# Splitting the sparse branch's weights on ScalarE and VectorE in place of GpSimd, with its first steps in another order

## The chip, the cores and the metric

The kernel runs on the 8 cores of one Trainium2 chip. Each core computes one block of 128 query positions (of 1024) of a decoder layer, and the cores do not exchange data. All run the same program on other inputs. The metric is the device time in microseconds of the slowest core, so a change counts only as far as the last core gets done earlier.

## The reference, cut to what matters

```python
h = _rms(x, ln_mix_g)
proj = h @ w_in                        # 16 pieces: queries, keys, values, gates of three mixers
o_gla = _gla(...)                      # chunked linear attention
o_sb  = _stick_breaking(sq, sk, sv)    # 4 heads of 128, log-sigmoid sums over all later keys
o_nsa = _nsa(nq, ...)                  # 8 heads of 64: compressed + 8 selected blocks + window of 512
merged = sigmoid(g_a) * (o_gla @ w_br_gla) + sigmoid(g_b) * (o_sb @ w_br_sb) + sigmoid(g_c) * (o_nsa @ w_br_nsa)
x = x + merged @ w_out
x = x + square(relu(_rms(x, ln_mlp_g) @ w_up)) @ w_down
```

In `_nsa` each head makes three softmaxes. The compressed one comes first, since the sum of its probabilities over the heads chooses the key blocks of the selected one (`top_k`, here by counting the larger scores). Everything is float32 in the reference.

## The kernel before, in words

**Products with weights.** Float32 precision is made from two halves of fewer bits. A weight slot is 128 partitions x 1024 numbers (256 rows of a matrix by 512 columns, 512 KB); it is loaded by a DMA from the SP queue into a stage buffer, its high part is made by a cast (`high`, line 267 on ScalarE and VectorE, line 265 on GpSimd, where it is a multiplication by one), its low part by a subtraction stage - high (`low`, line 279). A `product_unit` (line 302) is then six matmuls of 128x128 by 128x512: wh·hH, wh·hL, wl·hH for each half of the slot. Three pairs of buffers for high and low parts (wh, wl) turn round in the first half of the kernel, seven from the slot `late` on. A stage buffer is given back to the SP queue when the low part has been made; a pair when TensorE has used it (`w_used`).

**Stages.** (1) Projection of keys, values and decays; (2) linear attention and compression; (3) the sparse branch (`sparse_attention`), (4) the stick-breaking branch (`stick_breaking`), (5) merge and MLP. Stages 3 to 5 lie in one block of code, so each engine goes from one to the next by itself. The order of the work on every engine is written out by hand, step by step.

**The sparse branch.** There are 17 units (N = 17): unit 0 is the compressed softmax of all heads ("cmp"), then for each pair of heads two windows ("win", 640 keys) and two selections ("slc", 1024 keys). Steps 0 to 18 are a pipeline. In step s TensorE makes the scores of unit s, then some product units of other projections that are laid between (`steps[s]`; the value projection SV, then SQ and two slices of the gates), then the first transposes of the probabilities of unit s - 1 (`turn`), the products with the values of unit s - 2 (`values`), and the rest of the transposes. VectorE adds the bias table to the scores of unit s and takes the maximum (`front`), finishes the row sums of unit s - 1 (`factor`) and adds the output of unit s - 2 (`add_output`). ScalarE copies the transposes out and takes the exponential of unit s. In step 1 VectorE first finishes unit 0 (`cmp_normal`, lines 1669 to 1675), in step 2 it chooses the blocks (`choose`, lines 1681 to 1691), whose penalties ("pen") TensorE turns in step 3.

**Who makes the parts here.** GpSimd goes through the slots in their order: for the six value slots that are left (numbered 2 to 7 here, where 0 and 1 were split before) it makes the high and the low part, for the 17 later ones (8 to 24) the low part alone, whose high part ScalarE makes at the end of its steps 9 to 18 (`highs`).

**The stick-breaking branch.** Its steps are a pipeline too: TensorE makes scores two steps ahead, ScalarE takes abs, exp and log, VectorE makes the softplus and its two parts (lines 1892 to 1904), TensorE sums them over the keys in bank R (`sums`, `others`), VectorE subtracts the sum (`argument`, line 1909). Its output bank is the bank of the sparse branch's turned output, so it may be zeroed (`zero(OUT)`, line 1816) only once both parts of that output, oNH on ScalarE and oNL on VectorE (line 1921), have been read out (`sparse_low`).

## Time and profile before

| | us |
|---|---|
| median of three runs | 534.65 (534.29 to 551.81) |
| the profiled execution: its own time | 533.82 |
| its slowest core, from first to last instruction | 532.0 |
| its fastest core | 528.8 |

| Engine | busy us | share of the span |
|---|---|---|
| TensorE matmul | 510.3 | 96% |
| VectorE | 345.2 | 65% |
| ScalarE | 305.7 | 57% |
| GpSimd | 109.1 | 21% |

The profile is that of core 7, the slowest with core 4. TensorE is busy nearly all the time, so the kernel's time is TensorE's work plus the few places in which it waits, and plus what a lower clock costs it. On core 7 the sparse branch runs from 236.4 to 358.3 us, the stick-breaking branch from there to about 400 us.

### The profile page before, as it was taken

The page shows a single profiled execution, that of the slowest core. Times are in us where ns is not written, and L with a number is a line of the kernel's source. Part 1 is how long each engine was busy: PE and PEld are TensorE (multiplying, and loading weights), DVE is VectorE, ACT ScalarE, POOL GpSimd, SP SyncE. Part 2 cuts the span into 40 slices and gives each one's busy share as a digit, 9 for nine tenths or more (in the row PEclk, how much of TensorE's full clock was granted, in tenths as well). Part 3 has the DMA queues.
Part 4 walks back from the last instruction along what each step waited for, and adds up shares of the span by engine and source line. Part 5 has one row for each costly group of instructions (what it writes and reads, how often), then busy time and mean ns, then how long its engine had stood idle before and what let it go on. Part 6 is the DMA issues. An engine that isn't in the chain of part 4 may idle for free.

```text
span 532.0 us, 6958 instructions; the slowest of 8 cores (528.8 to 532.0 us)
## 1 busy us (share of the span) xinstructions
PE 510.3 (96%) x2613; PEld 420.1 (79%) x2613; DVE 345.2 (65%) x439; ACT 305.7 (57%) x442; POOL 109.1 (21%) x56
## 2 busy tenths in 40 slices
PE   2999999999999999988999999998989999999997
PEld 2998876677887888766888888886878677788886
DVE  3956799534133903927453465629788899998893
ACT  4925896645110233322253457796998678988881
POOL 1000000000000936654453017982000000000000
PEclk9999999999999999999999999999999999999999
DMA  7970745979330521223052218868979999999931
GB/s 217 328 225 4 171 178 158 290 202 261 128 107 14 149 79 45 99 76 143 1 157 80 81 39 250 276 193 263 333 231 304 343 336 330 337 337 326 335 116 41
DMA packets 30893, 100.89 MB, mean 190 GB/s; under 512 B 5819, under 2 KB 6331, under 8 KB 30860
## 3 DMA queue, kind: packets, MB, share of 16 engines
q1 hardware_dynamic: 30860, 100.45, 59.5%
q8 instruction: 21, 0.34, 0.3%
q14 instruction: 12, 0.10, 0.1%
HBM read 98.79 MB, written 0.60 MB: 187 GB/s over the span
## 4 chain that ended last, share of the span: by engine, by line
PE 42%; ACT 6%; DVE 6%; issue 2%; DVEq 0%; ACTq 0%
PE bank L302 29%; PE bank L1498 3%; ACT wh L267 3%; PE bank L1483 2%; PE bank L318 1%; PE bank L1455 1%; DVE sspH L1902 1%; PE bank L1459 1%; DVE ssp L1892 1%; DVE wl L279 1%; PE bank L2026 1%; DVE sspL L1904 1%; DVE ssp L1896 1%; DVE sB L1672 1%; PE bank L1729 1%
## 5 line engine op out<-in xcount | busy, mean ns | idle before, releaser
L279 DVE TENSOR_TENSOR wl<-stage,wh 128x1024 fp32r<-128x1024 f32 (+1 forms) x123 | 145.0, 1214 | 45.8 <-ACT wh L267 44.9
L267 ACT CAST wh<-stage 128x1024 fp32r<-128x1024 f32 (+1 forms) x140 | 141.9, 1047 | 51.2 <-PE bank L302 51.1
L302 PE MATMUL bank<-wh,hH 128*128 128x512 f32 (+2 forms) x272 | 107.2, 394 | 10.5 <-DVE hL L881 9.4
L302 PE MATMUL bank<-wl,hH 128*128 128x512 f32 (+2 forms) x272 | 103.6, 381 | 0.0
L302 PE MATMUL bank<-wh,hL 128*128 128x512 f32 (+2 forms) x272 | 103.5, 380 | 0.0
L279 POOL TENSOR_TENSOR wl<-stage,wh 128x1024 fp32r<-128x1024 f32 x32 | 78.2, 2459 | 32.9 <-ACT wh L267 31.7
L265 POOL TENSOR_TENSOR wh<-stage,one 128x1024 fp32r<-128x1024 f32 x15 | 29.1, 1938 | 220.2 <-POOLq L547 169.6
L302 PEld LDWEIGHTS bank<-wh,hH 128*128 128x128 f32 x272 | 52.0, 191 | 22.6 <-issue 13.6
L302 PEld LDWEIGHTS bank<-wl,hH 128*128 128x128 f32 x272 | 51.9, 191 | 9.0
L302 PEld LDWEIGHTS bank<-wh,hL 128*128 128x128 f32 x272 | 52.1, 192 | 7.7 <-issue 0.2
L302 PE MATMUL bank<-hH,wh 128*128 128x512 f32 x128 | 51.5, 402 | 0.0
L302 PE MATMUL bank<-hH,wl 128*128 128x512 f32 x128 | 50.0, 390 | 0.0
L302 PE MATMUL bank<-hL,wh 128*128 128x512 f32 x128 | 49.9, 390 | 0.0
L1586 ACT COPY pT<-bank 128x512 f32<-128x512 f32 (+2 forms) x34 | 17.3, 509 | 50.0 <-PE bank L1483 41.1
L302 PEld LDWEIGHTS bank<-hH,wh 128*128 128x128 f32 x128 | 24.0, 188 | 5.6 <-issue 0.7
L302 PEld LDWEIGHTS bank<-hH,wl 128*128 128x128 f32 x128 | 24.0, 188 | 5.2
L302 PEld LDWEIGHTS bank<-hL,wh 128*128 128x128 f32 x128 | 24.1, 188 | 4.5
L1652 DVE TENSOR_TENSOR sB<-bank,table 128x512 f32<-128x512 f32 (+1 forms) x32 | 17.4, 585 | 14.7 <-PE bank L1463 8.3
L302 PE MATMUL bank<-wh,h2H 128*128 128x512 f32 x64 | 25.9, 405 | 0.1
L1702 DVE SCALAR_TENSOR_TENSOR acc<-bank,small,acc 128x64 f32<-128x64 f32 x16 | 4.5, 284 | 32.2 <-PE bank L1498 32.1
L302 PE MATMUL bank<-wl,h2H 128*128 128x512 f32 x64 | 25.1, 392 | 0.0
L302 PE MATMUL bank<-wh,uH 128*128 128x512 f32 x64 | 25.0, 391 | 0.0
(316 smaller groups left out, 855.6 us busy)
## 6 DMA issues: line engine op xcount, KB each, us to landing
stage<-w_up SPq DMA_DIRECT2D x32, 512.0 KB, 15.3
stage<-w_down SPq DMA_DIRECT2D x32, 512.0 KB, 18.5
stage<-w_mg SPq DMA_DIRECT2D x24, 512.0 KB, 5.2
stage<-w_gv SPq DMA_DIRECT2D x8, 512.0 KB, 11.8
stage<-w_gk SPq DMA_DIRECT2D x8, 512.0 KB, 8.9
stage<-w_sk SPq DMA_DIRECT2D x8, 512.0 KB, 5.5
stage<-w_sv SPq DMA_DIRECT2D x8, 512.0 KB, 3.7
table<-bias_rev SPq DMA_DIRECT2D x8, 512.0 KB, 4.6
```

The source lines that it names most:

```text
L265: ins = eng.tensor_tensor(dst, src, with_dim(with_dim(one[:, 0], 1, 2), 2, n), ALU.mult)
L267: ins = eng.copy(dst, src)
L279: eng.tensor_tensor(WL[x_.part][:, :, 0:n], staged(x_), WH[x_.part][:, :, 0:n].bitcast(F32), ALU.subtract).then_inc(w_low[x_.part], 1)
L302: last = pe.matmul(dst, lhs, rhs, start=(j == 0 and n == 0), stop=(j == g.nslots - 1 and n == 5))
L318: last = pe.matmul(bank[b][:, :], x32[:, 2 * j + kk, :], staged(x_)[:, kk, :], start=(j == 0 and kk == 0), stop=(j == g.nslots - 1 and kk ...
L1455: pe.matmul(dst, qS[:, h, :], kH[br][:, cols], start=True, stop=False)
L1459: last = pe.matmul(dst, qP[:, h % (NH // 2), :], kL[0][0:64 + NSEL, cols], start=False, stop=True)
L1483: last = pe.transpose(b[:, i * P:(i + 1) * P], sB[u % 2][:, (a + i) * P:(a + i + 1) * P], const("ident"))
L1498: last = pe.matmul(dst, pT[u % 2][:, i, :], kv[:, t0 + i, c0:c0 + ND], start=(i == 0), stop=(i == n - 1))
L1586: act.copy(pT[u % 2][0:k, a:a + m, :], b[0:k, 0:m * P].rearrange("p (j c) -> p j c", j=m)).then_inc(t_out, 1)
L1652: dve.tensor_tensor(sB[u % 2][:, a * P:(a + m) * P], bank[SCORES[n % 2]][:, 0:m * P], table[h % 2][:, (t0 + a) * P:(t0 + a + m) * P], ALU. ...
L1672: link(dve.tensor_tensor(head_view, head_view, with_dim(csm[:, :], 2, NCMP), ALU.mult))
```

## The change

GpSimd has no work left in the sparse branch. ScalarE makes the high parts of the six value slots too, at the end of its steps 0, 1, 2, 4, 5 and 7, and VectorE makes all 23 low parts, at the end of the step after the one in which ScalarE made the high part (`lows_here`); slot 23's high part moves from ScalarE's step 18 to the end of its step 17. TensorE's steps 0 and 1 are written in another order: one product unit ahead of the scores of unit 0 instead of two, the turn of the gates behind these scores, all four product units of step 1 ahead of the first turn of unit 0, and the scores of unit 2 between its two turns. In the stick-breaking branch VectorE makes oNL in step 1, behind the argument of unit 0, instead of in step 0, and TensorE zeroes the output bank in step 3 instead of at the start of step 1.

```diff
@@ -1408,6 +1408,12 @@
             highs[step_of[SV[1], 3, 0]].append(split_here[1])
             for n, s_ in enumerate(split_here[2:]):
                 highs[last_values + n * (N + 2 - last_values) // len(split_here[2:])].append(s_)
+            highs[N].append(highs[N + 1].pop(0))
+            value_slots = [s_ for s_ in block_slots("nsa", "gla", SPLITS_AHEAD) if s_ < late]
+            for s_, at_step in zip(value_slots, (0, 1, 2, 4, 5, 7)):
+                highs[at_step].append(s_)
+            lows_here = {n + 1: highs[n] for n in range(N)}
+            lows_here[N + 1] = highs[N] + highs[N + 1]
             ends = [[(g, i) for g, j, i in st if j == g.nslots - 1 and g is not EARLY[1]] for st in steps]
 
@@ -1425,13 +1431,6 @@
-            @block.gpsimd
-            def _(pool):
-                for s in block_slots("nsa", "gla", SPLITS_AHEAD):
-                    if s < late:
-                        high(pool, s)
-                    low(pool, s)
-
@@ -1511,20 +1510,19 @@
                     if s == 0:
-                        for x_ in todo[:2]:
+                        for x_ in todo[:1]:
                             product_unit(pe, *x_, hH, hL)
+                        scores(s)
                         pe.matmul(bank[TURN][:, 0:24], const("flip"), gatef[:, :], start=True, stop=True).then_inc(g_turned, 1)
-                        scores(s)
-                        for x_ in todo[2:]:
+                        for x_ in todo[1:]:
                             product_unit(pe, *x_, hH, hL)
                         continue
                     if s == 1:
                         scores(s)
-                        for x_ in todo[:3]:
+                        for x_ in todo:
                             product_unit(pe, *x_, hH, hL)
                         turn(turn_of[0, 0])
-                        for x_ in todo[3:]:
-                            product_unit(pe, *x_, hH, hL)
+                        scores(s + 1)
                         turn(turn_of[0, 1])
                         continue
@@ -1536,7 +1534,7 @@
-                    if s < N:
+                    if 2 < s < N:
                         scores(s)
@@ -1714,6 +1712,8 @@
                     if s >= 2:
                         add_output(s - 2)
+                    for s_ in lows_here.get(s, ()):
+                        low(dve, s_)
             return o_turned, z_full, bank[TURN]
@@ -1818,13 +1818,14 @@
                     if s == 1:
-                        pe.wait_ge(sparse_low, 1)
-                        zero(OUT)
                         pe.wait_ge(fixed, 2)
                     if 1 <= s < N + 1:
                         sums(s - 1)
                     if 1 <= s < N - 1:
                         scores(s + 1)
+                    if s == 3:
+                        pe.wait_ge(sparse_low, 1)
+                        zero(OUT)
@@ -1916,12 +1917,12 @@
-                    if s == 0:
+                    if 1 <= s < N + 1:
+                        argument(s - 1)
+                    if s == 1:
                         dve.wait_ge(sparse_high, 1)
                         dve.tensor_tensor(oN[1][:, :, :].rearrange("p j c -> p (j c)"), sparse_out[:, :],
                                           oN[0][:, :, :].rearrange("p j c -> p (j c)").bitcast(F32), ALU.subtract).then_inc(sparse_low, 1)
-                    if 1 <= s < N + 1:
-                        argument(s - 1)
```

**TensorE, step 1 of the sparse branch, before.** Line 1479 is a turn of unit 0 (four transposes of sB0), lines 1455 to 1463 are the scores of unit 2, line 302 on bank3 is the last product unit of the step (each of its three rows stands twice, once for each half of the slot).

```order
L302 MATMUL bank2<-wl2_73,hH_101 128x512
L1479 MATMUL bank6<-cst_49,sB0_2339 63x128 x4
L302 MATMUL bank3<-wh2_72,hH_101 128x512
L302 MATMUL bank3<-wh2_72,hL_102 128x512
L302 MATMUL bank3<-wl2_73,hH_101 128x512
...
L1479 MATMUL bank6<-cst_49,sB0_2339 63x128 x4
L1455 MATMUL bank5<-kwH_125,qS_131 128x512
```

The same place after the change:

```order
L302 MATMUL bank3<-wl2_73,hH_101 128x512
L1478 MATMUL bank6<-cst_49,sB0_2339 63x128 x4
L1454 MATMUL bank5<-kwH_125,qS_131 128x512
L1460 MATMUL bank5<-kwL_127,qS_131 128x512
L1462 MATMUL bank5<-windowb_52,identb_51 128x512
L1454 MATMUL bank4<-kwH_125,qS_131 128x128
L1460 MATMUL bank4<-kwL_127,qS_131 128x128
L1478 MATMUL bank6<-cst_49,sB0_2339 63x128 x4
```

The first turn stands one product unit later, and the scores of unit 2 fill the room between the two turns.

**VectorE, end of step 2, before.** The last rows of `choose`, then `factor` of unit 1, `add_output` of unit 0 (line 1699) and `front` of unit 3.

```order
L1691 TENSOR_TENSOR pen_2346<-pen_2346,cst_49 128x16
L1663 RECIPROCAL small2_2352<-small2_2352 128x1
L1665 TENSOR_TENSOR small3_2353<-small2_2352,grev_2356 128x1
L1699 COPY acc_2347<-bank7 128x512
L1652 TENSOR_TENSOR sB1_2340<-bank5,table0_128 128x512
L1652 TENSOR_TENSOR sB1_2340<-bank4,table0_128 128x512
```

The same place after the change:

```order
L1689 TENSOR_TENSOR pen_2346<-pen_2346,cst_49 128x16
L1661 RECIPROCAL small2_2352<-small2_2352 128x1
L1663 TENSOR_TENSOR small3_2353<-small2_2352,grev_2356 128x1
L1697 COPY acc_2347<-bank7 128x512
L279 TENSOR_TENSOR wl1_71<-stage1_63,wh1_70 128x1024
L1650 TENSOR_TENSOR sB1_2340<-bank5,table0_128 128x512
L1650 TENSOR_TENSOR sB1_2340<-bank4,table0_128 128x512
```

The low part of slot 3 stands behind the output of unit 0, for which VectorE waits on TensorE; TensorE's second product unit of step 3 reads it.

**VectorE, end of the sparse branch, before.** The outputs of units 15 and 16, then the first softplus of the stick-breaking branch, its parts, oNL and two low parts.

```order
L1702 SCALAR_TENSOR_TENSOR acc_2347<-bank7,small3_2353,acc_2347 128x64 x2
L1886 UNCONDITIONAL_BRANCH
L1892 SCALAR_TENSOR_TENSOR ssp0_3790<-sa0_3796,se0_3788 128x512
L1896 TENSOR_TENSOR ssp0_3790<-ssp0_3790,cst_49 128x512
L1902 CAST sspH0_3794<-ssp0_3790 128x512
L1904 TENSOR_TENSOR sspL0_3792<-ssp0_3790,sspH0_3794 128x512
L1921 TENSOR_TENSOR oNL_122<-bank6,oNH_121 128x512
L279 TENSOR_TENSOR wl3_78<-stage8_76,wh3_77 128x1024
```

The same place after the change:

```order
L1700 SCALAR_TENSOR_TENSOR acc_2347<-bank7,small3_2353,acc_2347 128x64
L279 TENSOR_TENSOR wl6_84<-stage4_66,wh6_83 128x1024
L279 TENSOR_TENSOR wl0_69<-stage5_67,wh0_68 128x1024
L279 TENSOR_TENSOR wl1_71<-stage6_74,wh1_70 128x1024
L279 TENSOR_TENSOR wl2_73<-stage7_75,wh2_72 128x1024
L1887 UNCONDITIONAL_BRANCH
L1893 SCALAR_TENSOR_TENSOR ssp0_3788<-sa0_3794,se0_3786 128x512
L1897 TENSOR_TENSOR ssp0_3788<-ssp0_3788,cst_49 128x512
L1903 CAST sspH0_3792<-ssp0_3788 128x512
L1905 TENSOR_TENSOR sspL0_3790<-ssp0_3788,sspH0_3792 128x512
L279 TENSOR_TENSOR wl3_78<-stage8_76,wh3_77 128x1024
```

Four low parts (slots 21 to 24) stand ahead of the first softplus, and oNL is no longer behind its parts.

## Rows read from the trace of the kernel before

**Rows 1.** The cores: span and mean granted TensorE clock of core 3.
```profile
core 3: 531.2 us, clock 1.000
```

**Rows 2.** Timeline of TensorE, core 7 (start, duration, operation, idle time before and its releaser).
```profile
251.26 0.62 PE L1479 MATMUL bank<-cst,sB 128*63 128x128 f32 x4 [1.95 <-DVE sB L1675]
...
252.48 0.63 PE L302 MATMUL bank<-wl,hH 128*128 128x512 f32 x1
252.91 0.63 PE L302 MATMUL bank<-wh,hH 128*128 128x512 f32 x1
```

**Rows 3.** Core 3: line 1446 (scores of unit 0) and line 1475 (turn of pen).
```profile
L1446 PE MATMUL bank<-cmpmaskb,identb x1: 377/377/377, 239.8 to 239.8; 128*128 128x512 bf16 x1
...
L1475 PE MATMUL bank<-cst,pen x1: 271/271/271, 264.4 to 264.4; 128*16 128x128 f32 x1
```

**Rows 4.** The same two lines on core 7, in its timeline.
```profile
239.38 0.38 PE L1446 MATMUL bank<-cmpmaskb,identb 128*128 128x512 bf16 x1
...
265.54 0.27 PE L1475 MATMUL bank<-cst,pen 128*16 128x128 f32 x1
```

**Rows 5.** Timeline of VectorE, core 7, in step 1.
```profile
246.65 2.72 DVE L1672 TENSOR_TENSOR sB<-sB,small 128x504 f32<-128x504 f32 x1
...
250.44 0.68 DVE L1675 TENSOR_TENSOR sB<-sB,grev 128x504 f32<-128x504 f32 x1
```

**Rows 6.** Timeline of GpSimd, core 7: a low part of step 1, and the last six.
```profile
246.43 2.40 POOL L279 TENSOR_TENSOR wl<-stage,wh 128x1024 fp32r<-128x1024 f32 x1
...
347.88 15.03 POOL L279 TENSOR_TENSOR wl<-stage,wh 128x1024 fp32r<-128x1024 f32 x6 [1.94 <-ACT wh L267]
```

**Rows 7.** Timelines of VectorE and TensorE, core 7: output of unit 0; second product unit of step 3.
```profile
262.80 0.69 DVE L1699 COPY acc<-bank 128x512 f32<-128x512 f32 x1 [0.89 <-PE bank L1493]
...
264.18 0.39 PE L302 MATMUL bank<-wh,hH 128*128 128x512 f32 x1
```

**Rows 8.** Timeline of VectorE, core 7: into the stick-breaking branch, its first two softplus.
```profile
353.09 0.28 DVE L1702 SCALAR_TENSOR_TENSOR acc<-bank,small,acc 128x64 f32<-128x64 f32 x1 [3.62 <-PE bank L1498]
356.95 0.88 DVE L1892 SCALAR_TENSOR_TENSOR ssp<-sa,se 128x512 f32<-128x512 f32 x1 [3.58 <-ACT se L1855]
357.87 2.77 DVE L1896 TENSOR_TENSOR ssp<-ssp,cst 128x512 f32<-128x512 f32 x1
360.67 2.52 DVE L1902 CAST sspH<-ssp 128x512 fp32r<-128x512 f32 x1
...
364.44 2.35 DVE L279 TENSOR_TENSOR wl<-stage,wh 128x1024 fp32r<-128x1024 f32 x2
366.70 0.68 DVE L1892 SCALAR_TENSOR_TENSOR ssp<-sa,se 128x512 f32<-128x512 f32 x1
367.42 0.43 DVE L1902 CAST sspH<-ssp 128x512 fp32r<-128x512 f32 x1
```

**Rows 9.** Timeline of TensorE, core 7, around the bank's zeroing and in later steps.
```profile
362.47 0.39 PE L302 MATMUL bank<-wl,hH 128*128 128x512 f32 x1
364.57 0.39 PE L1816 MATMUL bank<-zerob 128*128 128x512 bf16 x1 [1.72 <-DVE oNL L1921]
...
369.23 0.50 PE L1803 MATMUL bank<-sspH,sstrictR 128*128 128x512 f32 x1 [0.15 <-DVE sa L1909]
...
378.46 0.50 PE L1803 MATMUL bank<-sspH,sstrictR 128*128 128x512 f32 x1 [0.32 <-DVE sa L1909]
```

**Rows 10.** Timeline of VectorE, core 7: end of step 15, start of step 16.
```profile
339.42 0.28 DVE L1702 SCALAR_TENSOR_TENSOR acc<-bank,small,acc 128x64 f32<-128x64 f32 x1 [0.50 <-PE bank L1498]
340.04 1.29 DVE L1652 TENSOR_TENSOR sB<-bank,table 128x512 f32<-128x512 f32 x2 [0.34 <-PE bank L1459]
```

**Rows 11.** Timeline of TensorE, core 7: its last turn in the sparse branch.
```profile
349.28 0.66 PE L1483 MATMUL bank<-cst,sB 128*128 128x128 f32 x4 [0.19 <-ACT pT L1586]
```

**Rows 12.** A stretch near the end, core 7: us, busy us (instructions) of PE, PEld, DVE, ACT, POOL, clock, DMA share, GB/s.
```profile
510.00:515.00 5.00, 5.00 (x25) 4.17 (x24) 4.28 (x4) 4.28 (x7) 0.00 (x0) 1.00 0.07 29
```

**Rows 13.** Timeline of ScalarE, core 7: the last high part of a weight.
```profile
519.42 1.06 ACT L267 CAST wh<-stage 128x1024 fp32r<-128x1024 f32 x1 [0.29 <-PE bank L302]
```

## Prediction, made before the changed kernel ran

> **What bounds the kernel now.** I read the page first: TensorE is busy for 510.3 of 532.0 us, so a change pays only where TensorE waits or runs at the lower clock, and only on the core that ends last. The view of the cores comes next: core 3 ends at 531.2 us [rows 1], 0.8 before core 7. Then I took the timelines of TensorE, VectorE, GpSimd and ScalarE through the sparse branch and the start of the stick-breaking branch. TensorE waits there in two places worth the name.
>
> The first is in step 1: it stands still for 1.95 us until VectorE has finished the probabilities of unit 0 [rows 2]. Behind that gap the matmuls of core 7 start 0.43 us apart (252.48 to 252.91) [rows 2], at a granted clock of half, the lower of the two levels (1.2 GHz). On core 3, whose clock is 1.000 over the whole run [rows 1], the same gap has no such stretch behind it. What it costs can be read from two marks: from the scores of unit 0 to the turn of the penalties core 3 needs 264.4 - 239.8 = 24.6 us [rows 3], core 7 265.54 - 239.38 = 26.16 [rows 4]. So 1.55 us are the clock's. Cores 2, 4, 5 and 7 have the slow stretch, the other four do not; from there to the end all eight take the same time.
>
> The second is at the start of the stick-breaking branch: the last product matmul starts at 362.47, 0.23 us after it the next could (the pace of the matmuls at full clock), and the zeroing of the output bank starts at 364.57, held by oNL on VectorE [rows 9].
>
> Both gaps have GpSimd in them. The multiplication on line 1672 takes 2.72 us, one of the same size four instructions on 0.68 [rows 5]; it ends at 249.37, just behind GpSimd's low part, which runs from 246.43 to 248.83 [rows 6]. In the second place VectorE's mask takes 2.77 and the cast 2.52 us, where the next cast takes 0.43 [rows 8], inside GpSimd's last six low parts, 347.88 to 362.91 [rows 6]. The Trainium skill (SBUF — State Buffer, Who interferes with whom) says that such an instruction waits for the whole of GpSimd's; by that the times would be what the rows show, and with GpSimd idle nothing of them would be left.
>
> **The change, part by part.**
>
> *First gap.* TensorE's scores of unit 0 come one product unit (six matmuls of 0.23, 1.4 us) earlier, but VectorE's first instruction now also waits for the gates, turned behind the scores and copied by ScalarE; I take 0.2 to 0.4 us for that, so VectorE starts 1.0 to 1.2 earlier. It loses the lock of 2.72 - 0.68 = 2.04 us. Unit 0 is then ready 3.1 us or more before 251.1, at about 248.0. TensorE asks for it one unit later than before: 249.3 + 1.4 = 250.7. So 2.7 us of cover are left and the gap goes: 1.95 us on every core, and 1.55 more on cores where the clock had fallen. The second turn waits for ScalarE's copy of the first, some 1.2 us after its start; the transposes and the scores of unit 2 between them take about 1.3. Nothing there.
>
> *A new wait in step 3.* The low part of slot 3 is now made by VectorE behind the output of unit 0, and that output waits for TensorE's products of step 2. Before, the output was copied at 262.80 for 0.69 us and TensorE began the slot's unit at 264.18 [rows 7]. A low part on VectorE is 1.2 us (two in 2.35 [rows 8]), so it would be ready at 262.80 + 0.65 + 1.2 = 264.65, plus the signal: 0.5 to 0.8 us late, the same on all cores and whatever is gained ahead of it, since both sides hang on the same matmuls. I take 0.6. Its bounds are 0 (the output's signal comes early enough) and 1.2 (a whole low part).
>
> *ScalarE's six high parts* are about 1.05 us each [rows 13]. They stand at the ends of its steps, where it waited for TensorE's turns for 2 to 5 us each time: nothing. If that cover were gone, they would cost 1.05 each.
>
> *VectorE's low parts.* 23 x 1.2 = 27 us of work move to it. Single ones in steps 1 to 12 lie in its waits for TensorE. From step 13 to 17 there are two or three each. In step 15 the output is added at 339.42, ending at 339.70, and the scores of unit 16 are taken at 340.04 [rows 10]; two low parts push that to 339.70 + 2.35 = 342.05, 2.0 us late. The exponential follows later, and TensorE turns the probabilities only in the next step, 3 us or so behind it; so these 2 us are covered, but for the last unit, where TensorE already waits 0.19 us for ScalarE [rows 11]. I add 0.2 there; bounds 0 and 2.0.
>
> *Loads.* A stage is given back when its low part is made. GpSimd was done at 362.91 [rows 6]; VectorE makes the last four from 353.09 + 0.28 = 353.4 [rows 8] on, 4 x 1.2 = 4.7 us, to 358.1. So the late loads start earlier, the middle ones up to 3 us later, with their high parts 8 us or more away: nothing. SP's table loads wait behind two or three loads held by low parts, and VectorE's additions release them later still: nothing either.
>
> *Second gap.* Those four low parts end at 358.1, 1.2 us behind the first softplus of before (356.95) [rows 8]. Softplus, mask, cast and low part without the lock take 0.72 + 0.72 + 0.46 + 0.69 = 2.6: ready at 360.7. TensorE has done the products of step 0 at 362.7 and no longer waits for oNL: it goes on at once, 1.9 us earlier than 364.57, and the 0.1 us of the zeroing leave this place as well. The wait of 0.15 at 369.23 [rows 9] goes too, since VectorE's side is 3 us earlier. Sum 2.2. After it TensorE's waits recur every second step (369.23, 378.46 [rows 9]: 9.2 us), a ring of scores, ScalarE, VectorE and sums; it starts 2.2 us earlier and keeps its length, and step 3 has room for the zeroing (its TensorE work is 4.3 of 4.6 us). So 2.2 us, neither more nor less; bounds 0.3 (VectorE so late that only the lock is saved) and 2.6.
>
> *The rest* is TensorE at full pace. The loads end by 510, with 29 GB/s in the stretch behind [rows 12], and the last high part is made at 519.42 [rows 13], waiting for a buffer and not for the load: 9 us of room for an end that comes 5 us earlier.
>
> **Sum.** Core 7: 1.95 + 1.55 + 2.2 - 0.6 - 0.2 = 4.9, from 532.0 to 527.1. Core 3: without the 1.55, 3.35, from 531.2 to 527.85. Core 3 is then last: the slowest core gains 4.15 us. The profiled execution took 533.82, 0.83 under the median of 534.65; with that its time becomes 529.7 and the median 530.5. I say **530.4**.
>
> **The rivals.**
> (A) *The clock falls all the same.* The second gap is nearly as long (1.72 us by the profile), and no slow stretch follows it; core 3 has the first gap and none either. So something beside the gap takes part. If a slow stretch of 1.55 us came back on the last core, for instance behind the new wait, it would end at 527.1 + 1.55 = 528.7 (core 7) or 527.85 + 1.55 = 529.4 (core 3): 531.4 to 532.1. The Trainium skill (TensorE: Matmul & The Clock Gate, Why this matters for your kernels) asks for longer idle gaps than this one before the clock drops; by that rule the gap is not the cause and 531.4 the outcome. The rows speak for the gap: the slow stretch begins right behind it on all four cores.
> (B) *VectorE late at the second gap.* If the tail of low parts runs 2 us longer than worked out (it has to wait for ScalarE's last four high parts), softplus(0) is the new release. It decides from 360.2 on; at 362 the second gain falls to about 0.3: 530.4 + 1.9 = 532.3.
> (C) *Slower: elementwise engines become the bound in steps 13 to 17.* The place is `front` behind the low parts. If the 2.0 us by which it is late reached TensorE in each of these five steps, that is 10 us against 4.15: 540.5. It decides from 0.8 us a step. Against it: VectorE's work in such a step is about 5.4 us of 5.3 for a selection, but 4.6 of 6.3 for a window, and they come in pairs.
> (D) *Better.* No wait in step 3 and none added at the last turn, a quick start of the slowest core: 528.6 to 529.6.
>
> **Chances.** Forecast 0.60 (529.6 to 531.3); A 0.10; B 0.13; C 0.07; D 0.10. The range from 528.4 to 533.2 takes in all but C and the far ends of the others. Two per cent, about what a measurement of this kernel can tell from no change, are 10.7 us: faster than 523.96 needs more than both gaps hold, 0.02; slower than 545.3 more than C in full, 0.02; within, 0.96.
>
> **What would show it.** GpSimd without a row behind 236 us; line 1672's successor at 0.68 us and the first turn without idle time before it; a wait of 0.5 to 0.8 us for VectorE's low part at the second product unit of step 3; clock 1.00 there on all eight cores, and the cores of before with the slow stretch gaining about 1.5 us more than the rest; in steps 13 to 17 `front` up to 2 us behind its scores, and TensorE without new waits; the sums of step 1 right behind the products of step 0, and every mark from there to the end shifted by the same amount. The prediction is wrong if TensorE waits for transposes in steps 14 to 17, if softplus(0) ends after TensorE's step 0, or if the gain shrinks again in the MLP, where loads would then be late.

## The result, and the profile after

The changed kernel takes **529.73 us** (median of six runs, 529.68 to 546.82) against **534.86** of the kernel before (six runs beside it, 534.29 to 551.81). In some executions of both kernels, and in most of those of the first four experiments, two or more cores run at a mean clock of 0.97 or less, and the ratios, single times and counts of cores in this document leave these out. The ratio is 0.9913, with a 95% interval of 0.9897 to 0.9929: 0.9% faster, inside the 2% that count as no change here. The forecast was 530.4, with a range of 528.4 to 533.2.

The profiled execution took 529.73 us with a span of 528.0, against 533.82 and 532.0 before. The page after, its first part and the line of VectorE's low parts (engine, busy us, share of the span, instructions; then the group, its busy us and mean ns, idle time before it and what ended that):

```profile
PE 509.9 (97%) x2609; PEld 420.1 (80%) x2613; DVE 356.0 (67%) x462; ACT 311.3 (59%) x448; POOL 42.5 (8%) x27
...
L279 DVE TENSOR_TENSOR wl<-stage,wh 128x1024 fp32r<-128x1024 f32 (+1 forms) x146 | 172.2, 1215 | 46.9 <-ACT wh L267 46.0
```

The view of the cores, three of the eight; it answers to [rows 1]:

```profile
core 2: 528.0 us, clock 0.999
...
core 5: 525.7 us, clock 1.000
core 7: 526.4 us, clock 1.000
```

No core has a mean clock under 0.999; before, cores 2, 4, 5 and 7 had 0.996 or 0.997. The rest of this section is core 2, which ended last.

What TensorE waits for from 234 to 400 us, before on core 3 and after on core 2 (line that waits, releaser: us in total, times, longest). Before:

```profile
PE bank L1803 <- DVE sa L1909: 2.4, 4, 1.1
PE bank L1479 <- DVE sB L1675: 1.9, 1, 1.9
PE bank L1816 <- DVE oNL L1921: 1.7, 1, 1.7
PE bank L302 <- PEq L1068: 1.1, 1, 1.1
PE bank L1483 <- ACT pT L1586: 0.2, 1, 0.2
```

After:

```profile
PE bank L1803 <- DVE sa L1910: 1.9, 2, 1.1
PE bank L302 <- PEq L1068: 1.1, 1, 1.1
PE bank L302 <- DVE wl L279: 0.6, 2, 0.3
PE bank L1482 <- ACT pT L1584: 0.2, 1, 0.2
```

The two gaps of 1.9 and 1.7 us are gone, two of the four waits for the argument (sa) as well, and there are two new ones of 0.3 for VectorE's low parts.

The first gap. VectorE's timeline (start, duration, operation, idle time before and its releaser), against [rows 5]:

```profile
241.41 0.68 DVE L1637 TENSOR_TENSOR sB<-bank,cbias 128x504 f32<-128x504 f32 x1 [4.07 <-ACT grev L1587]
...
245.57 0.69 DVE L1670 TENSOR_TENSOR sB<-sB,small 128x504 f32<-128x504 f32 x1
...
247.39 0.69 DVE L1673 TENSOR_TENSOR sB<-sB,grev 128x504 f32<-128x504 f32 x1
```

The multiplication that took 2.72 us takes 0.69. TensorE's timeline at the turn of unit 0, against [rows 2]:

```profile
251.31 0.39 PE L302 MATMUL bank<-wl,hH 128*128 128x512 f32 x1
251.53 0.60 PE L1478 MATMUL bank<-cst,sB 128*63 128x128 f32 x4
251.88 0.48 PE L1454 MATMUL bank<-kwH,qS 128*128 128x512 f32 x1
```

Unit 0 is ready at 248.08 and asked for at 251.53: 3.4 us of cover. The matmuls behind the turn keep full pace (1478 to 1454 is 0.35; the 0.43 of before is not there).

The second gap. VectorE into the stick-breaking branch, against [rows 8]:

```profile
351.65 4.62 DVE L279 TENSOR_TENSOR wl<-stage,wh 128x1024 fp32r<-128x1024 f32 x4
356.19 0.68 DVE L1893 SCALAR_TENSOR_TENSOR ssp<-sa,se 128x512 f32<-128x512 f32 x1
356.91 0.69 DVE L1897 TENSOR_TENSOR ssp<-ssp,cst 128x512 f32<-128x512 f32 x1
357.64 0.43 DVE L1903 CAST sspH<-ssp 128x512 fp32r<-128x512 f32 x1
358.10 0.69 DVE L1905 TENSOR_TENSOR sspL<-ssp,sspH 128x512 fp32r<-128x512 f32 x1
```

Mask and cast take 0.69 and 0.43 where they took 2.77 and 2.52. TensorE at the same place, against [rows 9]:

```profile
360.83 0.39 PE L302 MATMUL bank<-wl,hH 128*128 128x512 f32 x1
361.06 0.39 PE L1794 MATMUL bank<-sspH,striR 128*128 128x512 f32 x1
...
383.48 0.50 PE L1803 MATMUL bank<-sspH,sstrictR 128*128 128x512 f32 x1 [0.82 <-DVE sa L1910]
```

The sums follow the last product without a pause: the low part of softplus was ready at 358.79, 2.3 us before. The waits of 0.15 and 0.32 in [rows 9] are gone; the next two of the pattern, 0.82 and 1.09 long, are there as before.

The two new waits stand in steps 3 and 14, before slot 3's and slot 10's units:

```profile
261.20 0.40 PE L302 MATMUL bank<-wl,hH 128*128 128x512 f32 x1
261.93 0.49 PE L302 MATMUL bank<-wh,hH 128*128 128x512 f32 x1 [0.33 <-DVE wl L279]
262.26 0.39 PE L302 MATMUL bank<-wh,hL 128*128 128x512 f32 x1
...
326.67 0.28 PE L1460 MATMUL bank<-kwL,qS 128*128 128x128 f32 x1
327.20 0.50 PE L302 MATMUL bank<-wh,hH 128*128 128x512 f32 x1 [0.25 <-DVE wl L279]
```

A wait costs more than its idle time. The starts stand 0.73 apart instead of 0.23, and the next ones 0.33 instead of 0.23: 0.6 us lost for an idle time of 0.33. In step 14 the starts are 0.53 and then 0.34 apart; in the later kernel that has no wait there they are 0.11 and 0.29. That is 0.42 + 0.05, near 0.5 us, for an idle time of 0.25.

**Where the time came from.** Cores begin the sparse branch at different times (its first product matmul starts between 234.7 and 236.8 us before, 235.3 and 237.3 after), so I count from that start. The marks are the turn of pen, the zeroing of bank 7 behind the last turn (it was the sparse branch's output bank and becomes bank R; end of the sparse branch), the first transposes of the merged output (end of the stick-breaking branch) and the last turn of the MLP's u. Before, the first number is a core whose clock stays, the second one whose clock falls in step 1:

| mark, us from the start of the sparse branch | before | after, all eight cores to 0.1 |
|---|---|---|
| turn of pen | 27.6 / 29.1 | 26.1 |
| end of the sparse branch | 120.4 / 122.0 | 119.4 |
| end of the stick-breaking branch | 179.2 / 180.8 | 175.6 |
| last turn of u | 279.7 / 281.3 | 276.1 |

The gain is 3.6 us on a core without the slow stretch and 5.2 on one with it: 1.5 (3.05) by the turn of pen, half a microsecond of that given back by the end of the sparse branch, 2.55 more in the stick-breaking branch (58.8 to 56.25), and nothing after it. Of the profiled executions, core 7 before ended 295.6 us after its start at 236.39, core 2 after, 290.7 us after its start at 237.33. Of these 4.9 us, 0.9 went into the later start of the last core, and 4.0 are left of the span. (Core 2 lost 0.3 of the 5.2 in its last 8 us, where its clock is 0.94.) The starts scatter by about 2 us in each of the two kernels, so one pair of executions does not price the change; more runs do (below).

### The profile page after: what moved, and what is told of

It reads as the page before. It is cut to its first block, busy times and chain, and to the rows that moved or that the text cites. A ratio compares the mean times of both kernels' runs of the same rounds, so it can differ in the third digit from the quotient of the medians.

```text
span 528.0 us, 6954 instructions; the slowest of 8 cores (525.7 to 528.0 us)
## 1 busy us (share of the span) xinstructions
PE 509.9 (97%) x2609; PEld 420.1 (80%) x2613; DVE 356.0 (67%) x462; ACT 311.3 (59%) x448; POOL 42.5 (8%) x27
## 4 chain that ended last, share of the span: by engine, by line
PE 46%; ACT 5%; DVE 2%; issue 1%; DVEq 0%; ACTq 0%
PE bank L302 32%; PE bank L1497 4%; PE bank L1482 2%; ACT wh L267 2%; PE bank L318 1%; PE bank L1454 1%; PE bank L1729 1%; PE bank L1458 1%; DVE wl L279 1%; PE bank L2027 1%; PE bank L1811 1%; PE bank L1460 0%; DVE ssp L1893 0%; DVE sspL L1905 0%; ACT se L1850 0%
## 5 line engine op out<-in xcount | busy, mean ns | idle before, releaser
L279 DVE TENSOR_TENSOR wl<-stage,wh 128x1024 fp32r<-128x1024 f32 (+1 forms) x146 | 172.2, 1215 | 46.9 <-ACT wh L267 46.0
L267 ACT CAST wh<-stage 128x1024 fp32r<-128x1024 f32 (+1 forms) x146 | 148.0, 1046 | 51.5 <-PE bank L302 51.4
L265 POOL TENSOR_TENSOR wh<-stage,one 128x1024 fp32r<-128x1024 f32 x9 | 17.7, 1964 | 188.2 <-POOLq L547 170.5
L1497 PE MATMUL bank<-kv,pT 128*128 128x64 f32 x208 | 25.0, 271 | 0.0
L302 PE MATMUL bank<-wh,h2L 128*128 128x512 f32 x64 | 25.0, 390 | 0.0
L302 PE MATMUL bank<-wl,uH 128*128 128x512 f32 x64 | 24.9, 390 | 0.0
```

What stands on the lines that cost most here:

```text
L265: ins = eng.tensor_tensor(dst, src, with_dim(with_dim(one[:, 0], 1, 2), 2, n), ALU.mult)
L267: ins = eng.copy(dst, src)
L279: eng.tensor_tensor(WL[x_.part][:, :, 0:n], staged(x_), WH[x_.part][:, :, 0:n].bitcast(F32), ALU.subtract).then_inc(w_low[x_.part], 1)
L302: last = pe.matmul(dst, lhs, rhs, start=(j == 0 and n == 0), stop=(j == g.nslots - 1 and n == 5))
L1497: last = pe.matmul(dst, pT[u % 2][:, i, :], kv[:, t0 + i, c0:c0 + ND], start=(i == 0), stop=(i == n - 1))
```

## The experiments

**Theory L**: both gaps are VectorE instructions held by GpSimd (beside a GpSimd instruction they take about 2 us longer), and TensorE's new order is a second way around the first gap, independent of the first way. **Rival O**: the holds have no effect on TensorE, the written order made the gaps. **Rival P**: only GpSimd's removal can close the first gap. Later ones are named where they come.

### Only TensorE's new order

The kernel before with the new order of TensorE's first steps; GpSimd's parts and the stick-breaking branch as before.

```diff
-                        for x_ in todo[:2]:
+                        for x_ in todo[:1]:
                             product_unit(pe, *x_, hH, hL)
-                        pe.matmul(bank[TURN][:, 0:24], ...)
                         scores(s)
+                        pe.matmul(bank[TURN][:, 0:24], ...)
...
-                        for x_ in todo[:3]:
+                        for x_ in todo:
                             product_unit(pe, *x_, hH, hL)
                         turn(turn_of[0, 0])
+                        scores(s + 1)
...
```

> The kernel before with TensorE's new order of steps 0 and 1 alone; GpSimd keeps all its parts. Theory L (the two gaps are GpSimd's locks on VectorE, and the order is a second, separate way around the first one): the long multiplication stays over 2 us, but unit 0 is ready about 1.1 us earlier (about 13.6 us after the start of the branch instead of 14.7) and asked for 1.4 later (14.3), so the first gap is 0 to 0.5 us and no core has the slow clock there; the second gap stays at 1.7. Slowest core 1.5 to 2 us better: 533.0. Rival O (the locks are without effect, the written order alone made both gaps): first gap gone and long instruction of no account, second gap unchanged; same 533, but then the next three kernels differ. Rival P (only GpSimd's removal closes the first gap): at least 0.9 us of it stays, 534 or more.

TensorE's waits on core 2, from 234 to 400 us:

```profile
PE bank L1802 <- DVE sa L1908: 2.4, 4, 1.1
PE bank L1815 <- DVE oNL L1920: 1.7, 1, 1.7
PE bank L302 <- PEq L1068: 1.1, 1, 1.1
PE bank L1483 <- ACT pT L1585: 0.2, 1, 0.2
```

The first gap is gone, the second stays. The holds are still there. VectorE's timeline of the same core:

```profile
243.93 2.32 DVE L1671 TENSOR_TENSOR sB<-sB,small 128x504 f32<-128x504 f32 x1
...
247.40 1.66 DVE L1674 TENSOR_TENSOR sB<-sB,grev 128x504 f32<-128x504 f32 x1
```

Two multiplications are held here (2.32 and 1.66), unit 0 is ready at 249.06 and TensorE asks 0.8 us later, at 249.88. So rival P falls: the order alone closes the gap, with a cover of 0.8 us where the full change has 3.4. Turn of pen at 25.4, end of the sparse branch at 118.3, 1.1 *earlier* than with the full change, end of the stick-breaking branch at 177.0, last turn of u at 277.6. By that last mark the order alone is worth 2.1 us on a core whose clock stayed before and 3.7 on one whose clock fell, more than the 1.5 to 2 expected; the 533.0 of the whole kernel stays untested.

### Only the split

The changed kernel's high and low parts on ScalarE and VectorE, with TensorE's order and the stick-breaking branch of before.

```diff
...
+            lows_here = {n + 1: highs[n] for n in range(N)}
+            lows_here[N + 1] = highs[N] + highs[N + 1]
...
-            @block.gpsimd
-            def _(pool):
...
+                    for s_ in lows_here.get(s, ()):
+                        low(dve, s_)
```

> The changed kernel with the old order of TensorE's steps 0 and 1 and with oNL and the zeroing of the output bank where they were; only the split is moved from GpSimd to ScalarE and VectorE. Theory L: line 1672 takes 0.7 us, unit 0 is ready about 11.8 us after the start of the branch, asked for at 12.9, so no first gap; oNL is ready 1.3 us before TensorE's step 0 ends, so no second gap; the waits for the low parts of slots 3 and 10 (0.3 each) stay. Within 0.4 us of the changed kernel: 529.8. Rival O (order decides): first gap stays at 1 us or more with slow clock on some cores, second gap stays in part, 532 or more.

TensorE's waits on core 2, same stretch:

```profile
PE bank L1804 <- DVE sa L1910: 2.3, 3, 1.1
...
PE bank L302 <- DVE wl L279: 0.6, 2, 0.3
```

Both gaps go without any new order. 529.54 us (one run); turn of pen 26.1, end of sparse 119.4, of stick-breaking 175.8, last turn of u 276.3. The order and the moved zero are worth 0.2 us once GpSimd is out. Rival O falls.

### Only the stick-breaking branch

The kernel before with the argument ahead of oNL and the zero of the output bank two steps later.

```diff
                     if s == 1:
-                        pe.wait_ge(sparse_low, 1)
-                        zero(OUT)
                         pe.wait_ge(fixed, 2)
...
+                    if s == 3:
+                        pe.wait_ge(sparse_low, 1)
+                        zero(OUT)
...
```

> The kernel before with oNL and the zeroing moved as in the change, and nothing else; GpSimd works on. Theory L: the mask and the cast stay at 2.8 and 2.5 us, the sums of step 1 wait for the low part of the first softplus, ready only about 0.6 us before oNL was; the second gap shrinks from 1.7 to about 1.2, total 534.2. Rival O: the wait was oNL's place, the gap goes: 532.6.

TensorE's waits on core 3:

```profile
PE bank L1803 <- DVE sa L1910: 2.0, 3, 1.1
PE bank L1479 <- DVE sB L1675: 1.9, 1, 1.9
PE bank L1794 <- DVE sspL L1905: 1.2, 1, 1.2
```

The second gap changes its releaser and shrinks from 1.7 to 1.2: behind oNL stood softplus's own low part, held by GpSimd all the same. End of stick-breaking at 178.6 (180.2 with the slow clock), 0.6 less than before; 534.3 us (one run). The first gap and its slow stretch are untouched.

### Only the last six low parts

The kernel before, with the low parts of slots 19 to 24 made by VectorE; GpSimd makes all others.

```diff
...
+            mine = split_here[-6:]
+            lows_here = {n: [s_ for s_ in v if s_ in mine] for n, v in lows_here.items()}
...
-                    low(pool, s)
+                    if s not in mine:
+                        low(pool, s)
```

> The kernel before in its old orders, with the low parts of the last six slots (19 to 24) alone moved from GpSimd to VectorE, at the places of the change. Theory L: GpSimd is done before the first softplus, mask and cast take 0.69 and 0.43 us, the second gap goes (2.2 to 2.6 us) and the first stays at 1.95 with the slow clock on some cores: 532.4. Rival O: the second gap stays, as oNL is where it was, and four more low parts stand ahead of it: 534.9 or more.

TensorE's waits on core 1:

```profile
PE bank L1811 <- DVE sa L1917: 2.2, 3, 1.1
PE bank L1485 <- DVE sB L1681: 1.9, 1, 1.9
```

The second gap is gone though oNL and the zero stand where they stood; the first is as before. Mask and cast are short again (same core):

```profile
355.98 0.69 DVE L1904 TENSOR_TENSOR ssp<-ssp,cst 128x512 f32<-128x512 f32 x1
356.71 0.43 DVE L1910 CAST sspH<-ssp 128x512 fp32r<-128x512 f32 x1
```

End of stick-breaking at 176.8 (178.4 with the slow clock), 2.4 less than before; 531.67 us (one run). So of the 23 low parts that moved to VectorE, six carry the second gain.

### The two new waits, and the waits for the argument

Three kernels ran on one chip beside the changed one. The changed one first, as the yardstick:

> The changed kernel once more, as the yardstick of the three kernels beside it. Theory L: undisturbed runs near 529.7, ratio to before 0.991; both gaps gone, waits of TensorE for VectorE's low parts (slot 3 in step 3, slot 10 in step 14) and two waits for the argument in the stick branch. On an undisturbed core, counted from the start of its sparse branch: sparse branch over after 119.4, last turn of the output 276.1.

529.87 us (529.15 to 530.13, four runs) against 534.43 before (nine runs); ratio 0.9914, 0.9900 to 0.9928. The marks are those of the table to 0.1 us, on all eight cores.

**Low parts ahead of the output.** In steps 2 and 13 VectorE makes the first low part ahead of the output.

```diff
+                    here = list(lows_here.get(s, ()))
+                    if s in (2, 13):
+                        low(dve, here.pop(0))
                     if s >= 2:
                         add_output(s - 2)
-                    for s_ in lows_here.get(s, ()):
+                    for s_ in here:
                         low(dve, s_)
```

> The changed kernel, with VectorE making slot 3's low part in step 2 and slot 10's in step 13 ahead of the output instead of behind it; nothing else moves. Reading W (those two low parts come late only because they stand behind the output, and each costs TensorE more than the idle that the view shows: starts of matmuls 0.73 and 0.53 apart where 0.23 and 0.11 are usual, so 0.5 and 0.42, and 0.1 each of a refill behind them): both waits go, sparse branch over after 118.3 instead of 119.4, the end 1.1 earlier, near 528.6. Rival V (VectorE has no room at all there: what is gained for the low part is lost to the unit behind it): a new wait for the factor or the output appears and the sparse branch still ends after 119.0 to 119.6. Rival I (a wait costs what its idle says): 0.6 earlier, 118.8.

VectorE's timeline on core 5:

```profile
258.64 0.16 DVE L1663 TENSOR_TENSOR small<-small,grev 128x1 f32<-128x1 f32 x1
258.84 1.23 DVE L279 TENSOR_TENSOR wl<-stage,wh 128x1024 fp32r<-128x1024 f32 x1
260.17 0.69 DVE L1697 COPY acc<-bank 128x512 f32<-128x512 f32 x1
```

The low part now fills the 1.45 us in which VectorE waited for TensorE's products. Both waits are gone from TensorE's list. Turn of pen 25.5, end of the sparse branch 118.3, last turn of u 275.0: 1.1 us earlier at the end of the sparse branch on every core, as reading W has it, and not the 0.6 of the idle times (rival I); and no new wait takes the gain back (rival V). 528.89 us (four runs), ratio 0.9897 (0.9884 to 0.9911).

**Argument first.** The same kernel, and in the stick-breaking branch from step 2 on VectorE makes the last unit's argument ahead of this unit's softplus.

```diff
+                    if 2 <= s < N + 1:
+                        argument(s - 1)
                     if s < N:
                         softplus(s)
                         parts(s)
-                    if 1 <= s < N + 1:
-                        argument(s - 1)
+                    if s == 1:
+                        argument(0)
```

> The kernel of the experiment beside it (both low parts ahead of the output), and in the stick branch VectorE makes the argument of the unit before ahead of this unit's softplus from step 2 on. Reading W: TensorE's two waits for the argument (idle 0.82 and 1.09, starts 1.2 and 1.5 apart instead of 0.23, so 2.2 in all) end on the argument that stands behind a softplus, which itself waited 1.1 for ScalarE: they go, and the stick branch from first zeroing to first merged transposes takes 54.0 to 55.0 instead of 56.25; the whole near 527. Rival S (the chain of softplus is what the stick branch follows): the high parts of softplus come 0.7 later and TensorE waits there instead, 56.3 or more, no gain over the experiment beside it.

TensorE has no wait for VectorE left between 234 and 400 us (core 0, in full):

```profile
PE bank L302 <- PEq L1068: 1.1, 1, 1.1
PE bank L1482 <- ACT pT L1584: 0.2, 1, 0.2
```

And VectorE's timeline, with the argument (line 1913) ahead of softplus (1896):

```profile
377.09 1.23 DVE L279 TENSOR_TENSOR wl<-stage,wh 128x1024 fp32r<-128x1024 f32 x1 [0.63 <-ACT wh L267]
378.23 0.68 DVE L1913 TENSOR_TENSOR sa<-sa,bank 128x512 f32<-128x512 f32 x1
379.43 0.69 DVE L1896 SCALAR_TENSOR_TENSOR ssp<-sa,se 128x512 f32<-128x512 f32 x1 [0.52 <-issue]
```

The stick-breaking branch takes 53.7 us (118.3 to 172.0), 2.5 less than in the kernel beside it, a little more than the 2.2 worked out and just under the 54.0 to 55.0 expected. Rival S falls: nothing waits for the later softplus. **525.96 us** (525.65 to 526.54, five runs), ratio to before 0.9844 (0.9831 to 0.9858).

**GpSimd back, but for the last six.** Argument first and TensorE's new order as above; GpSimd makes the parts again as before the change, all but the low parts of slots 19 to 24.

```diff
+            mine = split_here[-6:]
...
+            @block.gpsimd
+            def _(pool):
...
+                    if s not in mine:
+                        low(pool, s)
```

> As the experiment before (argument first), but GpSimd makes again the high and low parts of the sparse branch as it did before the change, all but the low parts of the last six slots, which VectorE makes; TensorE's new order of the first steps and the later zero stay. Theory L (GpSimd's low parts harm only where VectorE is on the path, in the first steps, which the order alone gets around, and in the last ones, which VectorE's own low parts get around): no first gap, clock 1.00 on undisturbed cores in the first 30 us, sparse branch over after 118.3, stick branch as in the experiment before, the whole the same within 0.3. Rival G (GpSimd's work slows VectorE enough all along the sparse branch to be felt): waits for the output or the factor of 1 us and more, and the whole 1 us or more over the experiment before.

525.73 us (525.36 to 525.80, four runs), ratio 0.9837 (0.9824 to 0.9851), which overlaps the kernel above; the marks are the same to 0.1 us (25.4, 118.3, 172.0, 272.5). GpSimd's remaining work costs TensorE nothing where VectorE has cover, so rival G falls. Both kernels take less time than the one before and than the changed one (their intervals lie below its 0.9900 to 0.9928), still by less than 2%.

### The clock

In the kernel before, the slow stretch follows the first gap, but GpSimd is also at work there. **Theory K**: a pause of TensorE of about this length drops the clock on some cores, whatever made it. **Rival G2**: it was GpSimd's work beside it. The changed kernel with VectorE's sum of unit 0 repeated on the same operands brings the gap back with GpSimd idle:

```diff
-                    link(dve.tensor_reduce(csm[:, :], head_view, AX.X, ALU.add))
+                    for _ in range(9):
+                        link(dve.tensor_reduce(csm[:, :], head_view, AX.X, ALU.add))
```

Eight repeats, as here, then six and twelve.

> The changed kernel with VectorE's sum of unit 0 over the compressed keys repeated eight more times on the same operands (0.72 us apiece, 5.8 us), so that unit 0 is ready 16.5 us after the start of the sparse branch where TensorE asks at 14.2: a first gap of 2.3 us with GpSimd idle. Theory K (TensorE's clock falls on some cores after a pause of this length, whatever made it): on some of the eight cores the granted clock in the window from 246 to 262 us falls to about 0.9, and these are 1.3 to 1.8 longer by the second turn's end than the cores where it stays 1.00. Rival G2 (the clock fell in the kernel before because GpSimd was at work beside it): all cores stay at 1.00 and are late by the gap alone, 2.3 to 2.6.

TensorE on core 0 and, last line, on core 3, and core 0's row in the table of windows (us; busy us of PE, PEld, DVE, ACT, POOL; clock; DMA share; GB/s):

```profile
253.03 1.03 PE L1478 MATMUL bank<-cst,sB 128*63 128x128 f32 x4 [2.16 <-DVE sB L1674]
253.71 0.77 PE L1454 MATMUL bank<-kwH,qS 128*128 128x512 f32 x1
...
254.66 0.50 PE L302 MATMUL bank<-wh,hH 128*128 128x512 f32 x1 [0.61 <-DVE wl L279]
```

```profile
246.00:262.00 16.00, 13.84 (x65) 11.14 (x64) 14.01 (x29) 3.77 (x7) 0.00 (x0) 0.89 0.10 34
```

A gap of 2.16 us, GpSimd at 0.00, and the clock falls on cores 0, 1, 2, 4 and 5 (0.89 in the window) and stays at 1.00 on 3, 6 and 7. Rival G2 falls. At the end of the second turn of unit 0, where the expectation set its 1.3 to 1.8 us, cores 0, 1 and 4 are 1.3 to 1.4 later than those without the fall, cores 2 and 5, where the slow stretch begins later, only 0.8 and 0.65. By the end of the sparse branch the cores with the fall are 0.6 to 1.0 later (123.3 to 123.7 against 122.7), less than the 1.55 of before. The cores without it wait 0.61 for slot 2's low part right behind the second turn, and those with it do not: a slower TensorE uses up VectorE's lateness.

> The same with six repeats (4.3 us): unit 0 is ready at 15.1, a first gap of 0.9 us. Theory K: no core loses clock, since the waits of 0.82 and 1.10 in the stick branch cost none before the change; late by 0.9 to 1.2. Rival K2 (any pause here costs the clock): some cores at 0.9.

The gap is 0.8 and no core loses clock. The whole is 2.0 late at the end of the sparse branch and not 0.9 to 1.2, because TensorE also waits for slot 2's low part, which VectorE begins 4.3 us later: 0.61 idle, 0.85 by the starts of the matmuls.

> The same with twelve repeats (8.6 us): unit 0 is ready at 19.4, a first gap of about 5.2 us. Theory K: the clock falls on most cores or on all eight, 0.9 or less in the window. Rival G2: all at 1.00, late by 5.2 to 5.5.

A gap of 5.0 us; the clock falls on all eight cores, to 0.79 in the window on six and 0.89 on two.

Over all executions for which the clock of each core was recorded, the cores with a mean clock of 0.997 or less are:

| first gap | kernels | cores with the fall |
|---|---|---|
| none | changed (twice), order only, split only, low parts first, argument first, GpSimd back | 1 of 244 |
| 0.8 us | six repeats | 0 of 20 |
| 1.95 us | before, stick-breaking only, last six low parts | 101 of 184 |
| 2.2 us | eight repeats | 10 of 20 |
| 5.0 us | twelve repeats | 8 of 8 |

The mean does not say where the clock fell. In the profiled executions with a gap of 1.95 or 2.2 us it was right behind the gap on all cores with the fall but one: core 7 of the kernel with the stick-breaking branch alone kept 1.00 there and had 0.91 between 20 and 40 us. The one in the first row (a core of the kernel with the low parts first) was not in a profiled execution, so where it lost its clock stays open. So does what decides on which cores a gap of 2 us costs the clock. The length plays a part, by the rows for 0.8 and 5.0 us (the latter a single execution); and the kernel with the order alone keeps the second gap of 1.7 us, and none of its 34 cores has the fall.

## Why the prediction was right, and where it was not

The forecast of 530.4 against 529.73 holds, and its mechanism, GpSimd's hold on VectorE in both gaps and the clock behind the first, is the one the runs show. Its steps, in their order:

- **First gap** (1.95 on every core): right. GpSimd's hold is gone (0.69 for 2.72), and by the turn of pen the gain without the clock is 1.5 after slot 3's wait has taken 0.6, so 2.1 with the restart of the matmuls, which the idle time leaves out. VectorE starts 1.2 us earlier, as said; the cover is 3.4, not 2.7, since more than the multiplication had been held: the small operation two ahead of it takes 0.17 us now (245.13) and took 0.99. (The multiplication of 0.68 that the prediction compares with is two instructions on in the timeline, not four; the comparison stands.)
- **The clock** (1.55 where it had fallen): right. The cores with the fall gain 5.2, the others 3.6. Rival A does not hold: no slow stretch came back in the sparse or the stick-breaking branch. The Trainium skill (TensorE: Matmul & The Clock Gate, Why this matters for your kernels) asks for longer idle gaps than these 1.95 and 2.16 us. The measurement decides against it here: the clock fell on about half of the cores behind them, with and without GpSimd at work.
- **New wait in step 3** (0.6): right as a loss, 0.6 us by the starts of the matmuls and by the kernel that removes it (26.1 to 25.5 at the turn of pen). The view shows it as 0.33.
- **Single low parts in steps 1 to 12, pairs and threes from 13 on: "nothing"**. This step failed in one place. Slot 10's low part stands behind the output too, as slot 3's does, and TensorE waits for it in step 14: 0.5 us. The prediction worked the case out for slot 3 and did not work it out for each slot whose unit comes early in its step.
- **Last turn** (0.2, bounds 0 and 2.0): 0. TensorE waits 0.18 for ScalarE there, as it did (0.19 in [rows 11]). VectorE's `front` of the last unit is late by the 2 us worked out (scores taken at 340.25 behind two low parts), but the probabilities still come in time.
- **Second gap** (2.2, bounds 0.3 and 2.6): 2.55. VectorE's tail was right (counted from the last output of the sparse branch, the low parts end 1.0 us behind the place where the first softplus of before began, against 1.2 worked out; softplus is ready 2.3 before TensorE's need against 2.0). The step that missed is the last one: that the waits for the argument are a ring that keeps its length. Of those in [rows 9] the one of 0.32 went too, some 0.4 by the starts of the matmuls. And it is no ring that TensorE must follow: with the argument ahead of softplus all of them vanish.
- **Sum**: 4.9 and 3.35 worked out, 5.2 and 3.6 measured. For the slowest core 4.15 was taken, since core 3, which keeps its clock, was to end last. It was 4.0 in the span and 4.1 in the time of the profiled executions, but 4.8 and 4.6 over the two sets of runs (534.52 to 529.73 and 534.43 to 529.87, medians of the runs that count). That 4.15 meets the profiled pair is luck: each core gained 0.25 to 0.3 more than worked out, and the 5.2 of the last core of before, one with the fall, shrank to 4.0 because the last core after the change began its sparse branch 0.9 later and lost 0.3 in its last 8 us. In all nine runs of before in the second set the core that ended last was one with the fall (0.996 or 0.997): a single profiled execution, in which core 3 happened to start late, made that term too small.
- **Rivals.** B (VectorE late at the second gap) and C (steps 13 to 17 become bound) did not come: TensorE's waits in steps 13 to 17 are slot 10's and the 0.18 of before. D, the better end, needed no wait in step 3, and there is one.
- **"Loads: nothing"** holds: from the end of the stick-breaking branch to the last turn of u it takes 100.5 us before and after.

On the rule that an instruction of VectorE waits for the whole of GpSimd's (the Trainium skill, SBUF — State Buffer, Who interferes with whom): the rows agree. With GpSimd idle the mask and the cast are 0.69 and 0.43 instead of 2.77 and 2.52, and in the kernel with the order alone a multiplication with GpSimd beside it still takes 2.32.

## What to carry to other kernels

When a second engine's work is moved onto one that already feeds the critical engine, ask of every moved instruction what stands ahead of it in its new queue and who wants it first: here two of 23 stood behind a wait that had nothing to do with them, and an exchange of two lines gave back 1.1 us. An idle gap of the critical engine can cost more than its length: first its restart, then its clock, so closing one of 2 us was worth up to 3.7 (the turn of pen at 25.4 with the order alone, 29.1 before). And work that such a hold makes harmful is so only where its victim has no cover: moving six of 23 low parts, and TensorE's order, was as good as moving all.

## What the runs showed of the hardware beyond what I had expected

- TensorE's clock fell behind pauses of 1.95 and 2.16 us on half of the cores and behind 5.0 us on all, in the same program and with other cores of the same chip at full clock; behind 0.8 us, and behind the 1.7 us of the second gap in the kernel with the order alone, on none.
- The idle time that the profile gives for a wait is less than what the wait costs: 0.33 idle were 0.6 us, 0.25 were 0.5, since the first two matmuls behind a pause start 0.05 to 0.1 further apart than without it and part of the pause lies under the modelled end of the one before it.
- The hold seems to work in the other direction too: in the kernel with the order alone a low part of GpSimd that begins while VectorE's multiplication has 0.46 us to run took 2.73 us instead of 2.40 [rows 6]. This is read from one instruction and not tested.
